# Decoder layer on eight cores: where three staged loads land, the order of two ScalarE rows, and QW products on column halves

### Which function is being tuned?

```python
mod = jax.nn.silu(c) @ w_ada[l] + b_ada[l]              # 6 vectors of 1024: a 24 MB matrix times one vector
sh1, sc1, gt1, sh2, sc2, gt2 = jnp.split(mod[:, None, :], 6, axis=-1)
h = rmsnorm(x, g_pre_mix[l]) * (1.0 + sc1) + sh1
y = hybrid_mixer(h, ...)        # 4 differential heads with bias, 8 forgetting heads; causal softmax; output product w_o
x = x + gt1 * rmsnorm(y, g_post_mix[l])
h = rmsnorm(x, g_pre_ffn[l]) * (1.0 + sc2) + sh2
y = peer_ffn(h, ...)            # queries (w_pq), scores against sub_keys, top 16 twice, softmax gates,
                                # then for each of 8 heads x 16 picks: one row of peer_u (dot), gelu, one row of peer_v (sum)
x = x + gt2 * rmsnorm(y, g_post_ffn[l])
```

### Which lines change?

- `qw_hi` and `qw_lo` become one tile ordered by block, so that a block's two parts lie side by side in 8 KB. Two units of `w_ada` (16 and 17) are loaded into blocks 3 and 2 once passes 4 and 5 have been scored; units 13, 14 and 15 go through the ring. `w_o` and `w_pq0` wait for the blocks in which they lie.
- VectorE does unit 13 ahead of `row_max(6)` and unit 14 ahead of `row_max(7)`; units 15, 16 and 17 stand between the last `spread_sums` and `probs_low(4)`, where 13 to 16 stood.
- ScalarE copies `silu_row` ahead of the squares of its own rows.
- `heads_in` is sent with 8 rows and not with 104; the rest is a memset. It and the mask are loaded after the first query product, in the place of `spread` and `probs`.
- The products of `queries_by_keys` are issued by halves.

```diff
-ASIDE = {3: 0, 4: 1, 5: 2, 6: 3, 11: 0, 12: 1, 13: 0, 14: 1, 20: 0, 21: 1, 22: 2, 23: 3}
+ASIDE = {3: 0, 4: 1, 5: 2, 6: 3, 11: 0, 12: 1, 16: 2, 17: 3, 20: 0, 21: 1, 22: 2, 23: 3}
+FREED = {16: 3, 17: 2}
-             (96 * KB, "qw_hi", [P, KD, TT, P], F32R), (112 * KB, "qw_lo", [P, KD, TT, P], F32R)],
+             (96 * KB, "qw", [P, TT, 2, KD, P], F32R)],
-            [(64 * KB, "a_aside", [P, 4, 2 * D], F32)],
+            [(64 * KB, "a_aside", [P, 4, 2 * D], F32), (96 * KB, "a_freed", [P, TT, 2 * D], F32)],
+        qw_hi, qw_lo = qw[:, :, 0, :, :], qw[:, :, 1, :, :]
@@ ada_place
+            if a in FREED:
+                return a_freed[:, FREED[a], :]
@@ sync engine
-                if a in (13, 14):
-                    sp.wait_ge(ada_step, 2 * (a - 1))
-                elif a not in ASIDE and ring_index(a) >= A_SLOTS:
+                if a not in ASIDE and ring_index(a) >= A_SLOTS:
...
-            for a in range(15, 17):
+            for a in range(13, 15):
                 load_ada(a)
             sp.wait_ge(qw_mm, 2 * KD)
             load_o(0)
-            for a in (17, 13, 14, 18):
+            load_ada(15)
+            for a in FREED:
+                sp.wait_ge(scores_mm, 2 * TT - FREED[a])
                 load_ada(a)
+            load_ada(18)
+            sp.wait_ge(scores_mm, PASSES - 1)
+            load_o(3)
+            load_ada(19)
             sp.wait_ge(scores_mm, PASSES)
             load_o(2)
-            load_o(3)
-            load_ada(19)
+            sp.wait_ge(ada_step, 2 * 18)
             sp.dma_start(w_pq0[:, :, :, :], w_pq[0]).then_inc(pq_loaded[0], 16)
@@ GpSimd
-            pool.dma_start(heads_raw[:, :, :], heads_in).then_inc(mask_loaded, 16)
-            pool.dma_start(mask_raw[:, :], mask_in).then_inc(mask_loaded, 16)
...
-            pool.wait_ge(mask_loaded, 32)
+            pool.wait_ge(q_rows_mm, 1)
+            steps.after(nc.gpsimd.memset(heads_raw[:, :, :], 0.0))
+            for first in (0, CUM_LOW_ROW):
+                pool.dma_start(heads_raw[first:first + FOX_HEADS, :, :], heads_in).then_inc(mask_loaded, 16)
+            pool.dma_start(mask_raw[:, :], mask_in).then_inc(mask_loaded, 16)
+            pool.wait_ge(mask_loaded, 48)
@@ ScalarE
+            act.wait_ge(silu_mm, 1)
+            act.activation(silu_row[:, :], ps[:, 4:6, :].rearrange("p a n -> p (a n)"), ACT.Copy).then_inc(silu_row_ready, 1)
             act.wait_ge(xo_loaded, 16)
             act.activation(square[:, 0:HALF], xo[:, :], ACT.Square, accum_out=square_sum[:, TT:TT + 1]).then_inc(squares_ready, 1)
-            act.wait_ge(silu_mm, 1)
-            act.activation(silu_row[:, :], ps[:, 4:6, :].rearrange("p a n -> p (a n)"), ACT.Copy).then_inc(silu_row_ready, 1)
@@ softmax_exp
+                if n == 0:
+                    act.wait_ge(table_ready, 4)
@@ ahead of probs_high(4)
-            act.wait_ge(ada_step, 2 * 15)
+            act.wait_ge(ada_step, 2 * 13)
@@ VectorE
             spread_sums(5)
+            ada_tiles(2)
             row_max(6)
+            ada_tiles(2)
             row_max(7)
             spread_sums(6)
             spread_sums(7)
             ada_tiles(6)
             mod_out(2)
             mod_out(3)
-            ada_tiles(2)
             for n in range(TT, PASSES):
                 probs_low(n)
-            ada_tiles(6)
+            ada_tiles(4)
@@ queries_by_keys
-                        done = mm(to[:, :, u, :], wk_of[g][:, u, k * P:(k + 1) * P], q_t[:, u, :].rearrange("p (b c) -> p b c", b=TT), start=True, stop=True)
+                        done = by_halves(to[:, :, u, :], wk_of[g][:, u, k * P:(k + 1) * P], q_t[:, u, :].rearrange("p (b c) -> p b c", b=TT), True, True)
```

More of the change, by code:

```diff
@@ L174, in build_layer @@
         xo = sb("xo", [P, HALF])
-        q_t, mask, cum_rows, cum_heads, spread, probs, ident_r, product, diag, gate2, x1_rows, keys_sb = region(
+        q_t, mask, cum_rows, cum_heads, spread, probs, ident_r, heads_raw, mask_raw, product, diag, gate2, x1_rows, keys_sb = region(
             "turn", 14 * KB,
@@ L181, in build_layer @@
              (8 * KB + 512, "probs", [P, sum(P * (b + 1) for b in BLOCKS)], F32), (13 * KB + 512, "ident_r", [P, P], F32R)],
+            [(6 * KB + 512, "heads_raw", [CUM_ROWS, TT, P], F32), (8 * KB + 512, "mask_raw", [P, P], F32)],
             [(0, "product", [P, D], F32), (4 * KB, "diag", [P, DIAGS, max(GROUPS), OWN], F32), (8 * KB, "gate2", [P, HALF], F32),
@@ L196, in build_layer @@
         wfl_sb = vec[:, W_FL:].rearrange("p (k h) -> p k h", h=FOX_HEADS)
-        (silu_spread, square, table_sb, relb_rows, rstd_diag_x, lam_row, lam_prod, relb, relb_hl, table_r, heads_raw, mask_raw,
-         xt_hi, xt_lo, wq_diff, wk_diff, wq_fox, wk_fox, qw_hi, qw_lo,
+        (silu_spread, square, table_sb, relb_rows, rstd_diag_x, lam_row, lam_prod, relb, relb_hl, table_r,
+         xt_hi, xt_lo, wq_diff, wk_diff, wq_fox, wk_fox, qw,
          gt_diff, gt_fox, o_raw, o_sq, o_rstd, o_t, wv_fox, wv_diff, pt_fox_hi, pt_fox_lo, pt_diff_hi, pt_diff_lo,
-         a_aside,
+         a_aside, a_freed,
          wo_sb, w_pq0,
@@ L208, in build_layer @@
              (118 * KB, "lam_row", [P, 4, 64], F32), (119 * KB, "lam_prod", [P, 2, 64], F32), (120 * KB, "relb", [BIAS_ROWS, N_DIFF], F32),
-             (120 * KB + 512, "relb_hl", [BIAS_ROWS, N_DIFF], F32R), (121 * KB, "table_r", [BIAS_ROWS, BIAS_LEN], F32R),
-             (124 * KB, "heads_raw", [CUM_ROWS, TT, P], F32), (126 * KB, "mask_raw", [P, P], F32)],
+             (120 * KB + 512, "relb_hl", [BIAS_ROWS, N_DIFF], F32R), (121 * KB, "table_r", [BIAS_ROWS, BIAS_LEN], F32R)],
             [(0, "xt_hi", [P, KD, T], F32R), (16 * KB, "xt_lo", [P, KD, T], F32R),
@@ L520, in qw_high @@
                 if g == 0:
-                    act.wait_ge(table_ready, 4)
+                    act.wait_ge(table_ready, 2)
+                    act.wait_ge(lam_dots, 1)
                 else:
@@ L525, in qw_high @@
                     act.wait_ge(qw_mm, KD * g + k + 1)
-                    act.activation(qw_hi[:, k, :, :].rearrange("p b c -> p (b c)"), ps[:, qw_bank(k), :], ACT.Copy,
+                    act.activation(qw_hi[:, :, k, :], ps[:, qw_bank(k), :].rearrange("p (b c) -> p b c", b=TT), ACT.Copy,
                                    scale=mod[:, 1, k:k + 1]).then_inc(qw_hi_done, 1)
@@ L768, in query_sums @@
                 rows = [FOX_HEADS, TT, FOX_HEADS, BLK]
+                dve.wait_ge(table_ready, 4)
                 for first, part in ((ONE_ROW, own_hi[:, :, :].bitcast(F32)), (ONE_LOW_ROW, own_lo[:, :, :])):
@@ L785, in qw_low @@
                 dve.wait_ge(qw_hi_done, KD * g + k + 1)
-                low, high = (tile[:, k, :, :].rearrange("p b c -> p (b c)") for tile in (qw_lo, qw_hi))
-                V.scalar_tensor_tensor(low, ps[:, qw_bank(k), :], mod[:, 1, k:k + 1], high.bitcast(F32), ALU.mult, ALU.subtract).then_inc(qw_lo_done, 1)
+                low, high = (tile[:, :, k, :] for tile in (qw_lo, qw_hi))
+                V.scalar_tensor_tensor(low, ps[:, qw_bank(k), :].rearrange("p (b c) -> p b c", b=TT), mod[:, 1, k:k + 1], high.bitcast(F32), ALU.mult, ALU.subtract).then_inc(qw_lo_done, 1)
             def row_max(n):
@@ L1139, in scores @@
                     pe.wait_ge(qw_lo_done, KD * (n // TT) + k + 1)
-                    done = three(dst, qw_hi[:, k, b, :], qw_lo[:, k, b, :], xt_hi[:, k, 0:width], xt_lo[:, k, 0:width], False, k == KD - 1)
+                    done = three(dst, qw_hi[:, b, k, :], qw_lo[:, b, k, :], xt_hi[:, k, 0:width], xt_lo[:, k, 0:width], False, k == KD - 1)
                 done.then_inc(scores_mm, 1)
@@ L1367, in core_inputs @@
     w_v = np.stack([w_in[:, 1024:1536], w_in[:, 2560:3072]])
-    heads = np.zeros((CUM_ROWS, TT, P), np.float32)
-    for first in (0, CUM_LOW_ROW):
-        heads[first:first + FOX_HEADS] = head_rows()[:, None, :]
+    heads = np.repeat(head_rows()[:, None, :], TT, axis=1)
     shared = {
```

### What does the profiler show before the change?

The page is one execution under the profiler, slowest core; times in us unless marked ns, Lnnn a source line. Parts: engine busy times, 40 slices in busy tenths (PEclk is TensorE's granted clock), DMA queues, the critical chain, the costliest instruction groups (busy, mean ns, idle before and its releaser), DMA issues.

```text
span 390.6 us, 4717 instructions; the slowest of 8 cores (382.5 to 390.6 us)
## 1 busy us (share of the span) xinstructions
PE 252.7 (65%) x1812; PEld 155.3 (40%) x1812; DVE 234.3 (60%) x556; ACT 93.7 (24%) x198; POOL 78.2 (20%) x104
## 2 busy tenths in 40 slices
PE   0459599998996999985186555516564166533754
PEld 0158268797996987344061411101111011110211
DVE  1249945878949540149966944795347954444463
ACT  3346348148143253130131100120001100000002
POOL 5460000000000000005424233113322233212000
PEclk9999699999998799999569978667756866676766
DMA  6999999999952999996999999999999999999990
GB/s 161 336 298 335 316 318 321 337 343 338 337 221 76 308 313 331 359 379 214 305 316 347 343 341 344 341 346 341 324 321 344 344 331 352 325 347 343 331 368 27
DMA packets 18534, 121.26 MB, mean 310 GB/s; under 512 B 2078, under 2 KB 2334, under 8 KB 5328
## 3 DMA queue, kind: packets, MB, share of 16 engines
q0 software_dynamic: 9616, 67.80, 51.3%
q1 hardware_dynamic: 8384, 50.94, 38.7%
q10 hardware_dynamic: 512, 2.23, 2.1%
HBM read 120.70 MB, written 0.26 MB: 310 GB/s over the span
## 4 chain that ended last, share of the span: by engine, by line
DMA 49%; PE 30%; DVE 16%; issue 2%; ACT 2%; SPq 0%; DVEq 0%
DMA uv_rows<-in_peer_uv,ids 35%; DMA wq_diff<-in_w_q 7%; PE ps L1347 5%; PE ps L1116 4%; DVE uv_rows L1009 3%; DMA xo<-in_xo_in 3%; DMA a_aside<-in_w_ada 3%; PE ps L1051 3%; PE ps L1052 3%; PE ps L1053 3%; DVE uv_rows L693 2%; PE ps L1097 2%; PE ps L1060 2%; PE ps L1261 2%; DVE a_raw L693 2%; PE ps L1196 2%
## 5 line engine op out<-in xcount | busy, mean ns | idle before, releaser
L1347 PE MATMUL ps<-uv_rows,diag 128*64 128x512 f32 x256 | 89.2, 860 | 86.2 <-DVE diag L1021 86.2
L1009 DVE CUSTOM_DVE_ANT_0 uv_rows<-uv_rows,ps 128x1024 f32<-128x1024 f32 x64 | 77.1, 1219 | 66.6 <-DMA uv_rows<-in_peer_uv,ids 66.5
L445 POOL DMA_INDIRECT uv_rows<-in_peer_uv,ids x64 | 61.8, 965 | 273.6 <-DVE ids L991 156.8
L1347 PEld LDWEIGHTS ps<-uv_rows,diag 128*64 128x64 f32 x256 | 23.8, 194 | 149.3 <-DVE diag L1021 101.4
L646 ACT ACTIVATE act_sb<-dots 128x4 f32<-128x4 f32 (+2 forms) x19 | 3.9, 205 | 150.8 <-DVE dots L1009 150.8
L693 DVE CUSTOM_DVE_ANT_0 a_raw<-a_raw,silu_row 128x1024 f32<-128x1024 f32 x24 | 28.8, 1239 | 14.1 <-DMA a_raw<-in_w_ada 7.9
L693 DVE CUSTOM_DVE_ANT_0 a_aside<-a_aside,silu_row 128x1024 f32<-128x1024 f32 x16 | 18.9, 1218 | 4.3 <-DMA a_aside<-in_w_ada 4.2
L1051 PE MATMUL ps<-xt_hi,qw_hi 128*128 128x512 f32 (+3 forms) x64 | 20.7, 323 | 0.0
L1053 PE MATMUL ps<-xt_hi,qw_lo 128*128 128x512 f32 (+3 forms) x64 | 20.5, 320 | 0.0
L1052 PE MATMUL ps<-xt_lo,qw_hi 128*128 128x512 f32 (+3 forms) x64 | 20.5, 320 | 0.0
L1060 PEld LDWEIGHTS ps<-h,w_pq 128*64 128x64 f32 x384 | 13.8, 157 | 2.3 <-issue 2.0
(11 more groups left out here) (274 smaller groups left out, 431.9 us busy)
## 6 DMA issues: line engine op xcount, KB each, us to landing
a_raw<-in_w_ada SPq DMA_DIRECT2D x11, 1024.0 KB, 20.1
a_aside<-in_w_ada SPq DMA_DIRECT2D x8, 1024.0 KB, 20.9
w_pq<-in_w_pq SPq DMA_DIRECT2D x3, 2048.0 KB, 14.7
wo_sb<-in_w_o SPq DMA_DIRECT2D x4, 1024.0 KB, 16.2
uv_rows<-in_w_ada SPq DMA_DIRECT2D x4, 1024.0 KB, 12.9
wq_diff<-in_w_q SPq DMA_DIRECT2D x2, 1024.0 KB, 29.0
wk_diff<-in_w_k SPq DMA_DIRECT2D x2, 1024.0 KB, 35.9
wq_fox<-in_w_q SPq DMA_DIRECT2D x2, 1024.0 KB, 16.0
```

The lines of the kernel that those rows point to most:

```text
L445: pool.indirect_dma_start(uv_rows[:, n % UV_SLOTS, :], None, peer_uv, bass.IndirectOffsetOnAxis(ap=ids[:, n:n + 1], axis=0)).then_inc(uv_l ...
L1009: V.tensor_tensor_reduce(uv_rows[:, slot, 0:D], uv_rows[:, slot, 0:D], ps[:, 5:7, :].rearrange("p a n -> p (a n)"), 1.0, 0.0, ALU.mult, AL ...
L1347: done = mm(ps[half * OWN:(half + 1) * OWN, 0, :], diag[:, g % DIAGS, e, :], uv_rows[:, slot, D + half * HALF:D + (half + 1) * HALF], star ...
```

### What were the times without the change?

| | |
|---|---|
| time, 3 runs | 393.03 us median (391.16 to 394.9) |
| profiled execution | 392.41 us, span of its slowest core (core 6) 390.6 us |
| spans of the cores | 382.5 to 390.6 us |
| busy: PE / DVE / ACT / POOL | 252.7 / 234.3 / 93.7 / 78.2 us |
| chain that ended last, by engine | DMA 49%, PE 30%, DVE 16% |
| the gathers' share in that chain | 35% |
| bytes moved | 121.26 MB, mean 310 GB/s |

### Did it help?

Run time went down by 0.5%.

The kernel after takes 390.99 us in the median of 22 runs where the kernel before took 393.23 us, also in 22 runs: a ratio of 0.995, 95% interval 0.993 to 0.997, about 2 us less. In some executions of every kernel the cores of one die run at a lower clock and the time is some per cent longer; ratios, and means over executions, leave these out. The forecast was 388.7 us, 4.3 us less than the 393.03 us that were known then. The profiled execution took 390.78 us; its slowest core is core 4, with a span of 388.9 us (before: core 6, 390.6 us).

What follows compares the result with a forecast made beforehand. The prediction took TensorE to bound the kernel from 46 to 165 us and the gathers from near 178 us. Its terms 2.8 + 1.0 + 0.7 summed to 4.5 us, giving 388.5 us; it predicted 388.7 us, range 385.8 to 392.6.

Steps and rivals of the forecast that it cites:

- I count 2.8 us: TensorE's 3.6 us wait for the first low part of the forgetting probabilities: units 13, 14 earlier leave 0.8, gaining 2.8 us.
- The term for the QW products by halves, 1.0 us: QW products, 7.56 and 7.21 us: 64 half pairs at about 107 ns take 6.9 us; 1.0 us gained for both groups.
- The term for the head rows and the mask, 0.7 us: First query product's 2.0 us weight wait: 176 KB fewer head rows and 64 KB of mask moved later gain 0.7 us.
- The earlier copy of silu(c), forecast at 0: ScalarE's silu row ahead of its own squares: fills no DMA gap, so 0 us.
- The gathers took nothing back: From the first expert ids, near 178 us, gathers bound the kernel; ids coming earlier should move the end by as much.
- The way to the slower side that was named: Late mask and heads delay the first softmax; late units 16, 17 restore the wait, adding some 3 us: 396 us.

### Why the forecast of 4.3 us came out as 2

**The main cause of the gain is the wait that went.** TensorE waited for VectorE, which waited for a load of `w_ada` (unit 13) that was issued late, at 95.1 to 100.8 us; it is issued at 76.0 to 81.4 us now. The wait was 0.9 to 3.6 us on the eight cores before; it is 0.9 us now on all cores of one profiled execution and on seven of the other, where core 4 waited 1.6 us because unit 17 landed 1.3 us late. With the new places and order of the units alone, the kernel took 391.96 us, ratio 0.9957 (0.9934 to 0.9979), against 0.995 for the whole change. With the three other parts alone (the earlier copy of silu(c), the smaller and later load of head rows and mask, the QW products on column halves) it was slower, 1.0063. The way in which the forecast removed the wait was right: VectorE's 4.2 us of idleness are gone, and 0.9 us of the wait stays, where 0.8 was forecast.

**A cost that the forecast did not have: the clock behind the wait.** On cores 1, 5 and 6 the wait was followed by a granted clock of 0.50, which is 1.2 GHz of 2.4. On core 6 the value products behind it took 5.57 us and not 3.88 us. With ten more products, whose results are not used, put into the wait of the kernel before, the clock stayed at 1.00 on all cores and they took 3.95 us (5.64 without them, measured the same way). So core 6 gained 5.1 us between the last score pass and the product with `w_o`: 2.7 by the wait, 1.7 by the clock on the value products, and 0.7 by the clock on the six products just ahead of them (1.62 to 0.92 us). The forecast took 5.57 us as what issuing 128 of these products costs, and so did not see that it was a time at half the clock. The Trainium skill, "TensorE: Matmul & The Clock Gate", section "What's actually happening", gives two states, 1.2 GHz for an idle TensorE and 2.4 GHz for a busy one; the trace agrees, with 0.50 and 1.00 in whole stretches. The length of the wait does not sort the cores cleanly here: core 1 fell to 0.50 with a wait of 1.9 us, core 0 stayed at 1.00 with 2.3 us.

**The failed step: "I count 2.8 us", taken from the slowest core's profile as the gain of the metric.** The forecast took TensorE's wait of 3.6 us on that core, less the 0.8 that stays, as what the kernel would gain. The metric is the latest of eight cores. The gain of the stretch from the last score pass to the product with `w_o` was 0 on cores 4 and 7, 1.6 us in the mean, and 5.1 us on core 6. Once core 6 no longer waits, another core is the last: the latest core reached the product with `w_o` at 154.9 us before, and at 152.4, 153.1 and 153.7 us in the three profiled executions with the new places (alone, and twice in the whole change). Over all executions with the new places alone, the span of the slowest core was 1.6 us shorter in the mean (391.67 to 390.04 us). That 2.8 us would fit the one execution that was read is luck: core 6 lost 5.1 us there, and core 3, with hardly any wait, would have been the last at 152.1 us (an estimate, its 152.4 us less the 0.3 us that its stretch was longer than 43.1).

What makes the last core of the kernel after late is elsewhere: its first query weights landed late, so that its first query product began at 48.2 us where the others began at 43.2 to 46.6, and the granted clock was 0.50 there. The wait for the weights is not shown to be what lowered it: core 0 of the same execution did not wait for them, and its clock was 0.50 from 42 to 44 us. The kernel after, core 4, in stretches of 2 us; the last three numbers are granted clock, DMA share and GB/s, the first after the length is PE's busy time:

```profile
46.00:48.00 2.00, 0.00 (x0) 0.00 (x0) 2.00 (x5) 0.98 (x3) 0.00 (x0) 0.78 0.90 274
48.00:50.00 2.00, 1.79 (x5) 0.82 (x7) 1.26 (x7) 0.98 (x3) 0.00 (x0) 0.50 0.96 268
50.00:52.00 2.00, 2.00 (x8) 1.01 (x6) 0.11 (x1) 0.00 (x0) 0.00 (x0) 0.50 0.97 273
```

**The term for the QW products by halves, 1.0 us, was mis-sized.** The two groups took 7.56 and 7.21 us and take 7.21 and 7.16 us; the forecast had 6.9 for each. It has an arithmetic slip: it took a pair of halves with 512 columns at 447 ns and a quarter of that as 107 ns, but a quarter is 112 ns, and 64 pairs are then 7.2 us. That is what was measured: 112 ns (7.16 us over 64). The second group had been at 7.21 already, so 118 ns for one instruction was no base for both; the 7.56 was core 6's own, as the first group took 7.28 us from first to last start there and 7.14 on the seven others. With the halves alone eight cores show 0.35 us less in the mean for both groups (7.15 and 7.08 to 6.94 and 6.94, start to start), but from the first QW product to the last score pass it was 51.7 us in place of 51.6. By itself this part has a ratio of 1.0007 (0.9979 to 1.0036).

**The term for the head rows and the mask, 0.7 us, did not show.** Taking 0.28 MB away from the early loads was to bring the query weights 0.7 us sooner. By 45 us a core had moved 13.37 MB in the mean of the five profiled executions with the early head rows (13.32 to 13.40) and 13.16 MB in the mean of the three without (13.00, 13.15 and 13.35). Two of these three are of the same kernel, 13.35 and 13.00 MB, so what became of the 0.28 MB is not resolved. The first query product began at 45.7 and 45.4 us in those means, 0.3 us apart, while single executions' means lie between 45.2 and 46.0. The earlier copy of silu(c), forecast at 0, was not contradicted: alone 0.9965, with an interval up to 1.0001.

**The gathers took nothing back that can be shown.** From the first expert ids to the last addition took 208.9 us in the mean before and 209.7 after, but 209.4 to 210.1 us in all the other kernels, also in those whose ids came later than before. This is one execution each.

**The sum as it turned out:** forecast 2.8 + 1.0 + 0.7. Measured about 1.7 from the new places, which took away the wait and the half clock behind it (the ratio 0.9957 of 393.47 us). The other parts, forecast at 1.7 together, made 0.7 us on top of that (391.96 to 391.29 us on the same chip), which the intervals do not resolve; none of it can be traced to the halves. The way to the slower side that was named (mask and heads holding up the first softmax, units 16 and 17 late) came about on one core of the sixteen in the two profiled executions of the kernel after: unit 17 was 1.3 us late there.

**What stays open:** why the earlier copy of silu(c), the late small loads and the halves together were 0.6% slower on the old order of loads. Their trace shows the old wait grown to 3.2 us or more on five cores, with 21.07 MB per core moved between 45 and 110 us where there were 21.54, and unit 13 landing 1.9 us later in the mean. The halves alone and the copy alone did not do it; the late head rows and mask were not run by themselves. Open, too, is why one core waits longer than another for its first query weights. In the three profiled executions with the new places, the core whose first query product began last was also the last to reach the product with `w_o`.

### What carries over to other kernels?

Where the metric is the slowest of several cores, a wait read in that core's profile is not what its removal brings (here core 6 gained 5.1 us and the slowest core of an execution 1.6 in the mean): read the same wait and the same stretch on every core, and ask which core is last once it is gone. Price an idle wait of TensorE with the clock behind it: compare the same instructions with and without the wait ahead (here 5.57 against 3.88 us). A load that stands late in a fixed issue order, behind memory that becomes free late, is worth moving first: the new places did here what three smaller parts could not.

### What did the runs show of the hardware?

- Eight cores that load the same amounts do not get it at the same pace. By 45 us the cores 0 to 7 of the kernel before had moved 13.70, 12.94, 13.97, 12.90, 14.06, 12.71, 12.97 and 13.93 MB. Neighbours (0 and 1, 2 and 3, and so on) add up to 26.6 to 26.9 MB. The core that got less began its first query product 2.7 to 4.6 us after the one beside it. Which of the two gets less changed between executions of one kernel too: core 7 of the kernel after had 14.21 MB beside core 6's 12.69 once, and 12.43 beside 13.50 the other time. Over all eight profiled executions the sums were 25.7 to 26.9 MB. The Trainium skill, "HBM Reference", section "Specifications (TRN2)", says that the two cores of a domain share its bandwidth; the nearly equal sums agree with that, and in the kernel before the shares were uneven by up to a tenth.
- In the kernel before, a wait of 1.9 us was followed by the half clock on one core, and one of 2.3 us was not on another.
- 64 products of 128x128 weights by 128 float32 columns took 7.15 and 7.08 us from first to last start, and 6.94 and 6.94 us when each was issued as two column halves (means of eight cores).
